# Second weight piece split outside the block head, and the order of GpSimd's subtractions changed, in a two-layer hybrid model kernel

### Which function is being tuned?

```python
def rms_norm(x, w):
    xf = x.astype(jnp.float32)
    y = xf * lax.rsqrt(jnp.mean(xf * xf, axis=-1, keepdims=True) + NORM_EPS)
    return (y * w.astype(jnp.float32)).astype(x.dtype)

def swiglu(h, w_gate, w_up, w_down):
    return (jax.nn.silu(h @ w_gate) * (h @ w_up)) @ w_down
...
        x = x + swiglu(rms_norm(x, ffn_norm[i]), w_gate[i], w_up[i], w_down[i])
```

### Which lines change?

In two blocks that stand in front of a head (`direct_attention` for the GLA output block, `forget_attention` for the HGRN2 branch block) ScalarE and GpSimd now also split the second piece, right behind the first. In the two projections in front of the gate-up blocks (`apart=True`) they do so after the last piece's tiles, into a quarter of `w_hi` and `w_lo` that is free then; the gate-up block's four quarters are renumbered for it (`PAIR_AT`). Those four heads have `width` 0: no weight is split in them. In the heads that still split a second piece (SSD output, MLA, HGRN2 input, two retention branches, PEER), GpSimd makes tiles 3 and 5 first and the weight behind them, and VectorE makes tile 7's low half, as its last.

```diff
@@ class Normal
-    BY_POOL = (3, 5, 7)
-
     def __init__(self, c, ctx, weight, width=D, whole=None, ends=None, halves=None):
         self.c, self.weight, self.width = c, weight, width
+        self.by_pool = (3, 5) if width else (3, 5, 7)
+        self.by_vector = [k for k in range(DT) if k not in self.by_pool]
...
     def gpsimd(self, pool):
         c = self.c
+        for k in self.by_pool:
+            pool.wait_ge(self.high.sem, self.high.at(k + 1))
+            pool.tensor_tensor(self.lo(k), self.whole[:, k % 4, :], self.hi(k).bitcast(F32), ALU.subtract
+                               ).then_inc(self.odd_low.sem, 1)
         if self.width:
             at = slice(SLOT, SLOT + self.width)
             pool.wait_ge(c.hi_done.sem, c.hi_done.at(2))
             pool.tensor_tensor(c.w_lo[:, at], c.ring[:, at], c.w_hi[:, at].bitcast(F32), ALU.subtract
                                ).then_inc(c.lo_done.sem, 1)
-        for k in self.BY_POOL:
-            pool.wait_ge(self.high.sem, self.high.at(k + 1))
-            pool.tensor_tensor(self.lo(k), self.whole[:, k % 4, :], self.hi(k).bitcast(F32), ALU.subtract
-                               ).then_inc(self.odd_low.sem, 1)
...
         normal(6)
         normal(7)
         low(6)
+        if 7 not in self.by_pool:
+            low(7)
...
@@ linear_block
-    (loads, halved), c.started = c.started, (len(then), 1) if then else (0, 0)
+    (loads, halved), c.started = c.started, (len(then), 2 if apart else 1) if then else (0, 0)
...
             if then:
                 high_then(0)
+            if apart:
+                act.wait_ge(loaded[1].sem, loaded[1].at(16 * (total // 2) + 16))
+                act.copy(c.w_hi[:, SLOT + D:SLOT + 2 * D], raw(1)).then_inc(c.hi_done.sem, 1)
...
                 low_then(0)
+            if apart:
+                at = slice(SLOT + D, SLOT + 2 * D)
+                pool.wait_ge(c.hi_done.sem, c.hi_done.at(2 + total))
+                pool.tensor_tensor(c.w_lo[:, at], raw(1), c.w_hi[:, at].bitcast(F32), ALU.subtract
+                                   ).then_inc(c.lo_done.sem, 1)
...
@@ forget_attention, and alike in direct_attention (ScalarE, then GpSimd)
                 act.wait_ge(c.slot0_loaded.sem, c.slot0_loaded.at(16))
                 act.copy(c.w_hi[:, 0:D], c.ring[:, 0:D]).then_inc(c.hi_done.sem, 1)
+                act.wait_ge(c.slot1_loaded.sem, c.slot1_loaded.at(16))
+                act.copy(c.w_hi[:, SLOT:SLOT + D], c.ring[:, SLOT:SLOT + D]).then_inc(c.hi_done.sem, 1)
...
                 pool.wait_ge(c.hi_done.sem, c.hi_done.at(1))
                 pool.tensor_tensor(c.w_lo[:, 0:D], c.ring[:, 0:D], c.w_hi[:, 0:D].bitcast(F32), ALU.subtract
                                    ).then_inc(c.lo_done.sem, 1)
+                pool.wait_ge(c.hi_done.sem, c.hi_done.at(2))
+                pool.tensor_tensor(c.w_lo[:, SLOT:SLOT + D], c.ring[:, SLOT:SLOT + D],
+                                   c.w_hi[:, SLOT:SLOT + D].bitcast(F32), ALU.subtract).then_inc(c.lo_done.sem, 1)
...
-    c.started = (2, 1)
+    c.started = (2, 2)
...
@@ swiglu
+PAIR_AT = (0, 3 * D, D, 2 * D)
...
-            normal = Normal(c, inner, lambda k: c.col(f"ffn_norm{layer}", k))
+            normal = Normal(c, inner, lambda k: c.col(f"ffn_norm{layer}", k), 0)
...
-                            at = slice((2 * u + r) * D, (2 * u + r + 1) * D)
+                            at = slice(PAIR_AT[2 * r + u], PAIR_AT[2 * r + u] + D)
```

More of the change, by code:

```diff
@@ L318, in close @@
         self.high.close(DT)
-        self.low.close(DT - len(self.BY_POOL))
-        self.odd_low.close(len(self.BY_POOL))
+        self.low.close(len(self.by_vector))
+        self.odd_low.close(len(self.by_pool))
     def scalar(self, act):
@@ L369, in vector @@
         low(6)
+        if 7 not in self.by_pool:
+            low(7)
     def ready(self, pe, k):
-        if k in self.BY_POOL:
-            pe.wait_ge(self.odd_low.sem, self.odd_low.at(self.BY_POOL.index(k) + 1))
+        if k in self.by_pool:
+            pe.wait_ge(self.odd_low.sem, self.odd_low.at(self.by_pool.index(k) + 1))
         else:
-            pe.wait_ge(self.low.sem, self.low.at((0, 1, 2, 4, 6).index(k) + 1))
+            pe.wait_ge(self.low.sem, self.low.at(self.by_vector.index(k) + 1))
 def first_pieces(w):
@@ L430, in linear, with linear_block @@
 def linear(c, w, kt, nb, hi, lo, dst, add=False, src=None, then=None, beside=None, root_of=None, normal=None,
-           width=D, more=None, ends=None, loads=()):
+           width=D, more=None, ends=None, loads=(), apart=False):
     with ExitStack() as ctx:
         linear_block(c, ctx, w, kt, nb, hi, lo, dst, add, src, then, beside, root_of,
-                     Normal(c, ctx, normal, width, None, ends, (hi, lo)) if normal else None, more, loads)
-def linear_block(c, ctx, w, kt, nb, hi, lo, dst, add, src, then, beside, root_of, normal, more, extra=()):
+                     Normal(c, ctx, normal, width, None, ends, (hi, lo)) if normal else None, more, loads, apart)
+def linear_block(c, ctx, w, kt, nb, hi, lo, dst, add, src, then, beside, root_of, normal, more, extra=(), apart=False):
     np_ = 1 if kt <= DT else 2
@@ L1887, in even_layer @@
                              first_pieces(d["w_out_even2"]))
-            linear(c, d["w_out_even2"], DT, DT, hh, hl, c.xT, add=True, normal=lambda t: c.col("gla_norm", t % 2),
-                   ends=(lambda t: x.moved[:, t, :], lambda t: k[:, t // 2, :]), root_of=c.xT, then=first_gate_up(d, 0))
+            linear(c, d["w_out_even2"], DT, DT, hh, hl, c.xT, add=True, normal=lambda t: c.col("gla_norm", t % 2), width=0,
+                   ends=(lambda t: x.moved[:, t, :], lambda t: k[:, t // 2, :]), root_of=c.xT, then=first_gate_up(d, 0),
+                   apart=True)
 def first_gate_up(d, layer):
     return [d["w_gate_up"][layer, 0, :, 0:D], d["w_gate_up"][layer, 0, :, D:2 * D]]
+PAIR_AT = (0, 3 * D, D, 2 * D)
 def swiglu(c, layer, then):
@@ L1962, in low @@
                     def low(p, m):
-                            u, at = m % 2, slice((2 * (m % 2) + m // 2) * D, (2 * (m % 2) + m // 2 + 1) * D)
+                            u, at = m % 2, slice(PAIR_AT[m], PAIR_AT[m] + D)
                             pool.wait_ge(c.hi_done.sem, c.hi_done.at(1 + m) + p * 4)
@@ L1983, in tile @@
                     def tile(m, k):
-                        w0 = (2 * (m % 2) + m // 2) * D
+                        w0 = PAIR_AT[m]
                         at = slice(w0 + k * P, w0 + (k + 1) * P)
@@ L2618, in mla @@
     linear(c, d["w_o"], DT, DT, hh, hl, c.xT, add=True,
-           root_of=c.xT, then=first_gate_up(d, 1))
+           root_of=c.xT, then=first_gate_up(d, 1), apart=True)
 def forget_gates(c, f, F, lower):
@@ L2888, in mix2 @@
                 o = (lambda t: hi[:, t, :]), (lambda t: lo[:, t, :])
-                linear(c, d["w_branch_hg"], DT, DT, *o, y_hg, normal=lambda t: c.col("hg_norm_w_2", t),
+                linear(c, d["w_branch_hg"], DT, DT, *o, y_hg, normal=lambda t: c.col("hg_norm_w_2", t), width=0,
                        ends=(lambda t: q[:, t, :], lambda t: f[:, t, :]), then=first_pieces(d["w_ret"]))
```

### What did one profiled run look like?

The page is one execution under the profiler, slowest core; times in us unless marked ns, Lnnn a source line. Parts: engine busy times, 40 slices in busy tenths (PEclk is TensorE's granted clock), DMA queues, the critical chain, the costliest instruction groups (busy, mean ns, idle before and its releaser), DMA issues. The chain is left out here.

```text
span 3812.3 us, 50272 instructions
## 1 busy us (share of the span) xinstructions
PE 3602.6 (94%) x17241; PEld 2991.6 (78%) x17241; DVE 1951.2 (51%) x3519; ACT 1392.0 (37%) x2156; POOL 1615.7 (42%) x838
## 2 busy tenths in 40 slices
PE   8899899998999999998899999999999999999998
PEld 6667678786677878787687777779999999788886
DVE  6724333204552330127516122358899991787886
ACT  3333332224553222221211332333348994333334
POOL 4344354344205434441243344445786776422221
PEclk9999999999999999999999999999999999999999
DMA  5123133222003322220123122234878997999996
GB/s 164 39 81 94 39 95 98 87 95 93 23 18 94 99 89 92 83 92 24 40 93 95 55 83 81 86 102 139 266 242 292 379 383 265 365 361 348 343 343 229
DMA packets 274589, 580.13 MB, mean 152 GB/s; under 512 B 119648, under 2 KB 153824, under 8 KB 273040
## 3 DMA queue, kind: packets, MB, share of 16 engines
q1 hardware_dynamic: 237584, 444.07, 35.4%
q0 software_dynamic: 36864, 134.23, 10.1%
HBM read 523.66 MB, written 54.56 MB: 152 GB/s over the span
## 5 line engine op out<-in xcount | busy, mean ns | idle before, releaser
L425 PE MATMUL ps<-h_hi,w_hi 128*128 128x512 f32 x1880 | 752.3, 400 | 59.1 <-DVE h_lo L355 31.5
L426 PE MATMUL ps<-h_lo,w_hi 128*128 128x512 f32 x1880 | 743.3, 395 | 0.0
L427 PE MATMUL ps<-h_hi,w_lo 128*128 128x512 f32 x1880 | 742.4, 395 | 0.0
L572 POOL TENSOR_TENSOR w_lo<-ring,w_hi 128x1024 fp32r<-128x1024 f32 (+1 forms) x172 | 443.9, 2581 | 659.1 <-ACT w_hi L537 659.1
L425 PEld LDWEIGHTS ps<-h_hi,w_hi 128*128 128x128 f32 x1880 | 359.8, 191 | 157.4 <-issue 45.5
L537 ACT CAST w_hi<-ring 128x1024 fp32r<-128x1024 f32 (+1 forms) x172 | 191.1, 1111 | 743.1 <-PE ps L427 718.7
L426 PEld LDWEIGHTS ps<-h_lo,w_hi 128*128 128x128 f32 x1880 | 360.6, 192 | 75.5 <-issue 2.2
L427 PEld LDWEIGHTS ps<-h_hi,w_lo 128*128 128x128 f32 x1880 | 360.0, 191 | 76.2
L3305 POOL TENSOR_TENSOR w_lo<-ring,w_hi 128x1024 fp32r<-128x1024 f32 x142 | 359.0, 2532 | 141.2 <-ACT w_hi L3180 139.9
L3180 ACT CAST w_hi<-ring 128x1024 fp32r<-128x1024 f32 x270 | 283.1, 1049 | 371.1 <-PE ps L427 305.5
L3356 PE MATMUL ps<-h_hi,w_hi 128*128 128x384 f32 (+1 forms) x1152 | 401.9, 349 | 7.6 <-DVE h_lo L355 6.1
(11 more groups left out here) (424 smaller groups left out, 6748.5 us busy)
## 6 DMA issues: line engine op xcount, KB each, us to landing
ring<-in_expert_u SPq DMA_DIRECT2D x128, 512.0 KB
ring<-in_expert_v SPq DMA_DIRECT2D x128, 512.0 KB
ring<-in_w_gate_up SPq DMA_DIRECT2D x88, 512.0 KB
acts<-expert_gelu SPq DMA_DIRECT2D x128, 192.0 KB
gates<-peer_region SPq DMA_DIRECT2D x48, 512.0 KB
peer_region<-acts SPq DMA_DIRECT2D x128, 192.0 KB
peer_region<-gates SPq DMA_DIRECT2D x128, 192.0 KB
ring<-in_w_down SPq DMA_DIRECT2D x32, 704.0 KB
```

The source lines that it names most:

```text
L425: pe.matmul(out, w_hi, x_hi, start=start, stop=False)
L426: pe.matmul(out, w_hi, x_lo, start=False, stop=False)
L427: return pe.matmul(out, w_lo, x_hi, start=False, stop=stop)
L572: pool.tensor_tensor(half(c.w_lo, s), raw(s), half(c.w_hi, s).bitcast(F32), ALU.subtract).then_inc(c.lo_done.sem, 1)
```

### What were the times without the change?

| | before |
|---|---|
| median of three runs | 3814.06 us (3812.29 to 3815.13) |
| profiled execution | 3814.17 us, span 3812.3 us |
| granted TensorE clock, mean | 0.974 |
| busy: PE | 3602.6 us (94%) |
| busy: VectorE | 1951.2 us (51%) |
| busy: GpSimd | 1615.7 us (42%) |
| busy: ScalarE | 1392.0 us (37%) |
| TensorE waiting for VectorE's low halves of L355 (four groups of the waits) | 31.5 + 19.6 + 6.2 + 6.1 us |

### What did the forecast say?

TensorE is busy 94% of the span, so the change can only win where it stands idle. The terms, -7.6 + 1.55, sum to about -6 us: 3808.0 us, range 3802.5 to 3813.0.

### What happened to the run time?

Run time stayed within half a per cent, down by 0.32%.

| | before | after |
|---|---|---|
| median of seven runs each | 3814.06 us (3811.78 to 3817.40) | 3801.10 us (3797.36 to 3804.99) |
| ratio, 95% interval | 1 | 0.9968 (0.9957 to 0.9979) |
| profiled execution | 3814.17 us, span 3812.3 us | 3801.10 us, span 3799.3 us |
| granted TensorE clock, mean | 0.974 | 0.977 |

What follows compares the result with a forecast made beforehand.

Steps and rivals of the forecast that it cites:

- Four heads: GLA output, both gate-up and HGRN2 branch heads: without GpSimd's weight subtraction each returns 1.9 us, 7.6 us in all.
- HGRN2 attention: Before the HGRN2 branch block: a second GpSimd subtraction holds VectorE's decay multiplications, costing about 1.55 us more.
- Six other heads: Heads keeping the subtraction: moved behind GpSimd's two tiles, it loses the 1.75 us at the end instead, near zero net.
- The forecast's rival: Same six heads: late hold leaves TensorE two tiles without cover, 2.4 us each, 3822.5 us; chance of slower 0.09.

### Why was the prediction right in direction and too small?

The larger part of the gain is what the change was forecast to do: it took GpSimd's weight subtraction out of the heads of four blocks (a head is the stretch in which a block's eight activation tiles are normalised and split while TensorE begins on them). A second part was put at nothing: the new order of the subtractions in the head of the MLA block. With the weight subtraction taken out of four heads alone the kernel ran at 0.9978 of before (0.9969 to 0.9987), about -8.4 us. With these and the MLA block's new order it ran at 0.9959 (0.9945 to 0.9973), an interval that covers the whole change's 0.9968; with the whole change and only the MLA block's order put back, at 0.9987 (0.9978 to 0.9997).

**Four heads, forecast -1.9 us each, -7.6 in all: right in sum.** The heads of the GLA output, both gate-up blocks and the HGRN2 branch became shorter by 2.15, 1.23, 2.27 and 2.18 us, together 7.8. VectorE's second low half there takes 0.69 us in place of 2.4 to 2.7. With only the order of the six other heads changed, these four kept their lengths (15.31, 17.22, 17.50 and 15.31 us). What holds the low half is a GpSimd subtraction that runs at the same time; VectorE's own addition with an operand in PSUM kept its 0.69 us under such a subtraction. The Trainium skill, page "SBUF — State Buffer", section "Who interferes with whom", says that a VectorE instruction with two SBUF inputs contends with a GpSimd instruction that reads SBUF, and that one with at most one SBUF input, outside the modes that use two ports, does not; the trace agrees with both halves (2.44 against 0.69 us).

**HGRN2 attention, forecast +1.55 us: the hold was under-sized, the price over-sized.** In front of the HGRN2 branch block GpSimd now splits a second weight piece, and its subtraction holds a pair of VectorE's multiplications for 2.24 us more. From the first decay product to the next head the attention took 112.1 us before and 113.5 after, +1.4 us, so that part of it was made up later. With the order alone changed, so without the second subtraction, it took 113.0, and in five kernels with it 112.95 to 113.54: the net price is at most 1.4 us and not clear of the scatter.

**Six other heads, forecast near zero in each: the step that failed.** It said that a hold moved from the second low half to the last two loses the same 1.75 us at the other end. That came out near zero in four of them, 1.2 us shorter together, but not in the MLA head (-3.6 us) nor in the PEER head (+4.0 us). The six add up to -0.8 us in the traces, near the forecast's zero only because these two errors cancel. In the MLA block the piece is twice as wide, so that the hold is 4.6 us, and TensorE has two tiles of products, six matmuls, for each activation tile. The subtraction and the low half that it holds, before:

```profile
886.00 4.53 POOL L337 TENSOR_TENSOR w_lo<-ring,w_hi 128x2048 fp32r<-128x2048 f32 x1 [9.08 <-ACT w_hi L328]
...
886.47 4.60 DVE L355 TENSOR_TENSOR h_lo<-whole,h_hi 128x512 fp32r<-128x512 f32 x1 [0.97 <-ACT h_hi L330]
```

and after:

```profile
885.07 4.60 POOL L341 TENSOR_TENSOR w_lo<-ring,w_hi 128x2048 fp32r<-128x2048 f32 x1
...
885.15 5.67 DVE L355 TENSOR_TENSOR h_lo<-whole,h_hi 128x512 fp32r<-128x512 f32 x2
```

These are the stretches of the MLA head before: up to TensorE's start, the hold, TensorE at half clock, TensorE at full clock (windows; the clock is the third figure from the end):

```profile
882.24:884.99 2.75, 0.00 (x1) 0.03 (x1) 2.25 (x4) 2.74 (x3) 0.00 (x0) 0.66 0.67 197
884.99:891.12 6.13, 2.90 (x6) 1.81 (x6) 5.16 (x3) 1.98 (x3) 4.53 (x1) 0.50 0.35 147
891.12:896.90 5.78, 5.78 (x14) 4.55 (x15) 5.23 (x8) 3.12 (x5) 3.06 (x3) 0.51 0.90 331
896.90:902.94 6.04, 6.04 (x28) 4.97 (x27) 0.00 (x0) 0.00 (x0) 0.80 (x1) 1.00 0.08 31
```

and after:

```profile
875.58:878.33 2.75, 0.00 (x1) 0.03 (x1) 2.25 (x4) 2.74 (x3) 0.00 (x0) 0.82 0.67 206
878.33:884.40 6.07, 6.07 (x15) 4.78 (x16) 5.07 (x9) 3.84 (x6) 1.87 (x2) 0.52 0.34 144
884.40:892.68 8.28, 7.54 (x33) 5.88 (x32) 6.39 (x5) 1.25 (x2) 5.27 (x2) 1.00 0.25 67
```

Before, TensorE stood idle for 3.2 us in the hold and then ran 11.8 us (5.78 + 6.04) without a break: behind the hold it was the bottleneck, not VectorE, whose last low half ended at 896.4. After, it runs without a break from its first product up to the last stretch, its clock comes up while it works, and the 4.6 us hold falls where it has a backlog: it loses only 0.74 us in that stretch (8.28 - 7.54). The head fell from 20.70 to 17.10 us. In the changed kernel with this head alone put back to the old order it took 19.53 us; put back, with TensorE kept at full clock by thrown-away products, 18.21. So of the 3.6 us at least 1.1 are the idle time in front of a TensorE that is the bottleneck even at full clock, and up to 2.5 are half clock. How long the clock stays down varies: the same old order took 20.70 us in one trace and 19.48 and 19.53 in two others. The Trainium skill, page "TensorE: Matmul & The Clock Gate", part 1, names two rates of this clock, 1.2 and 2.4 GHz; these stretches show them as granted clocks of 0.50 to 0.52 and of 1.00.

**The PEER head went the other way.** There the next GpSimd weight subtraction follows the moved one at once, and VectorE's last two low halves wait for one each (timeline after; start, duration, engine):

```profile
2491.77 2.37 POOL L341 TENSOR_TENSOR w_lo<-ring,w_hi 128x1024 fp32r<-128x1024 f32 x1
...
2491.86 5.59 DVE L355 TENSOR_TENSOR h_lo<-peer_region,h_hi 128x512 fp32r<-128x512 f32 x2
...
2494.08 2.82 POOL L3330 TENSOR_TENSOR w_lo<-ring,w_hi 128x1024 fp32r<-128x1024 f32 x1
...
2494.74 0.79 PE L3381 MATMUL ps<-h_hi,w_hi 128*128 128x512 f32 x1 [1.66 <-DVE h_lo L355]
...
2497.50 0.80 PE L3381 MATMUL ps<-h_hi,w_hi 128*128 128x512 f32 x1 [1.54 <-DVE h_lo L355]
```

TensorE waits twice and its clock comes back later: 25.60 us in place of 21.64. The forecast's rival, a late hold without cover that costs time, is what happened in this one head. But with this head alone put back the kernel's ratio was again 0.9968, and the part behind the head was 1.5 us shorter after than before, so this loss can't be seen in the total.

**The sum.** -7.8 - 3.6 - 1.2 + 4.0 + 1.4 - 1.5 = -8.7 us can be placed: the four heads, MLA, the four heads near zero, PEER, the HGRN2 attention and the part behind the PEER head. The medians differ by 13 us, the interval is 8 to 16. The two profiled executions differ by 13.0; the other 4.3 lie in stretches where TensorE's products are the same before and after, and there a difference of two single executions shows no effect of the change. The stretch between the SSD output head and the GLA output head, in the changed kernel, with the PEER head put back and with the MLA head put back, three kernels with the same instructions up to there:

```profile
217.55:442.51 224.96, 209.05 (x1012) 166.07 (x1010) 73.18 (x96) 69.23 (x95) 87.25 (x40) 0.99 0.24 73
```

```profile
219.32:449.97 230.65, 213.77 (x1012) 168.45 (x1010) 71.01 (x97) 69.02 (x95) 89.71 (x40) 0.97 0.22 71
```

```profile
218.86:443.79 224.93, 208.97 (x1012) 166.04 (x1010) 73.19 (x97) 69.24 (x95) 87.23 (x40) 0.99 0.23 73
```

5.7 us more at a granted clock of 0.97 in place of 0.99. The trace before had 230.90 us there, so 5.9 us of the pair's difference lie in this stretch, and the same code shows as much without a change. Other such stretches went the other way. Over all runs half clock did become rarer: the mean granted clock was 0.977 to 0.979 in the seven runs after and 0.972 to 0.976 in 38 runs before. Clock times span gives, as an estimate, 169 us at half clock in place of 197; half of that difference, 14 us, is the most that it can be worth, and it is more than the 8.7 us placed above. Which stretches carry this on average stays open, and the clock isn't all of it: with the MLA head put back it was 0.976 to 0.980, yet the kernel ran at 0.9987 (0.9978 to 0.9997). One contradiction stays open too: the order alone, without the four heads, ran at 1.0009 (1.0000 to 1.0018), up to 7 us slower and no faster, though its MLA head was 3.6 us shorter; its heads together were 0.2 us shorter than before. So the MLA head's order is the failed step as far as is known: its direction is shown, its size in the total is not. The range, which ended at 3802.5 us, had no room for the MLA term and for this scatter; 3801.1 lies 1.4 us outside.

### What carries over to other kernels?

Before calling a moved hold neutral, ask which engine has the backlog at each of the two places: a hold early in a head starves an engine that is still at half clock and has more work per tile, and a hold late in the head, behind a backlog, costs little (19.5 to 20.7 us against 17.1). Look also at what GpSimd does next, since two of its subtractions in a row held two VectorE instructions, one after the other (0.69 us each became 5.59 for both). For changes of a few tenths of a per cent, compare the touched stretches one by one over several traces; the difference of two spans holds the clock of stretches that nobody touched.

### What did the hardware show that was not expected?

- A GpSimd subtraction behind another starts before the VectorE instruction that waited for the first is through: VectorE's two low halves ended 5.59 us after the first of them began, under two subtractions of 2.37 and 2.82 us.
- Stretches with the same products on TensorE took one of two lengths: 359.0 or 361.7 us behind the first gate-up head (four profiled executions each), 224.9 or 230.7 to 230.9 us between the SSD and the GLA output heads (two and six of eight). The longer ones have the lower granted clock.
- 24 thrown-away products in a block's head, 5.9 us of TensorE, made the head 1.3 us shorter (19.53 to 18.21, one execution each), with the granted clock at 1.00 all through it.
